# Two passes in place of three for the last feed-forward block's up slabs and the last gate slabs

## What was changed

The 22 up slabs of the last block and the last 4 gate slabs go through a new `packed_x_slab`: the last two refreshes of x store the 64 tokens' high and low parts side by side in 128 columns, and each 128 rows of weights take two matmuls of 512 columns in place of three. The result has high-row sums in 64 partitions and low-row sums in the other 64. ScalarE copies the bank to SBUF (`low_rows`), TensorE adds the lower rows to the upper ones in the bank with one matmul by a piece of the identity (`add_low_rows`), and then Silu or Sigmoid reads the whole sum. The up jobs use three banks in turn in place of two, a job's transpose comes one job later than before, and the down sums, the projection and the residual move to other banks. The last embedding works on 64 tokens in place of 66.

```diff
@@ -165,7 +165,10 @@
...
+        low_rows = nc.alloc_sbuf_tensor_at("low_rows", [P, QUADS, HALF], F32R, offset=normed_at)
...
+        PACKED_UP_BANK = (0, 1, 2)
+        FIRST_DOWN_BANKS, DOWN_BANKS = {"E": (4, 5), "M": (6, 7)}, {"M": (1, 3), "O": (3, 5)}
...
+        PLE_BANKS, GATE_BANKS = ((4, 5), (4, 1)), (0, 6)
+        PLE_GROUP = ("M", "O")
...
+        def high_cols(g):
+            return slice(AT[g], AT[g] + TOK[g]) if g != "O" else slice(0, OWN)
+        def x_high(k, g):
+            return x_hi[:, k, high_cols(g)]
+        def x_low(k, g):
+            return x_lo[:, k, high_cols(g)] if g != "O" else x_hi[:, k, OWN:2 * OWN]
...
+            def packed_ffn(layer, half):
+                n0, count = FIRST["up", layer, half], FJOBS * (2 * layer + half - 1)
+                def copy_low(j):
+                    act.wait_ge(slab_used, n0 + 2 * j + 2)
+                    nc.scalar.activation(low_rows[:, 0, :], bank[PACKED_UP_BANK[j % 3]][:, :], ACT.Copy).then_inc(up_copied, 1)
+                def silu(j):
+                    act.wait_ge(up_whole, j + 1)
+                    if j >= 2:
+                        act.wait_ge(inner_ready, count + j - 1)
+                    nc.scalar.activation(gate[0:OWN, j % 2, :], bank[PACKED_UP_BANK[j % 3]][0:OWN, 0:256],
+                                         ACT.Silu).then_inc(silu_ready, 1)
+                def inner_high(j):
+                    act.wait_ge(inner_turned, count + j + 1)
+                    dst, _, src = inner_places(layer, half, j)
+                    nc.scalar.activation(dst, src, ACT.Copy).then_inc(inner_hi, 1)
+                for j in range(FJOBS + 1):
+                    if j > 0:
+                        copy_low(j - 1)
+                    split_to(n0 + 2 * j + 3)
+                    if j > 0:
+                        silu(j - 1)
+                    if j > 1:
+                        inner_high(j - 2)
+                    split_to(n0 + 2 * j + 4)
+                split_to(FIRST["down", layer, half] + 4)
+                inner_high(FJOBS - 1)
+                split_to(FIRST["down", layer, half] + 8)
+                warm(ACT.Sqrt)
...
+                n0, n, packed = FIRST["ple_gate", layer], TOK[PLE_GROUP[layer]], PLE_GROUP[layer] == "O"
                 for h in range(QUADS):
                     split_to(n0 + 2 * h + 3)
                     act.wait_ge(slab_used, n0 + 2 * h + 2)
-                    nc.scalar.activation(ple_s[0:MAIN, h * HALF:(h + 1) * HALF], bank[(0, 6)[h]][0:MAIN, :],
+                    if packed:
+                        nc.scalar.activation(low_rows[:, h, :], bank[GATE_BANKS[h]][:, :], ACT.Copy).then_inc(gate_copied, 1)
+                        act.wait_ge(gate_whole, h + 1)
+                    nc.scalar.activation(ple_s[0:n, h * HALF:(h + 1) * HALF], bank[GATE_BANKS[h]][0:n, :],
                                          ACT.Sigmoid).then_inc(sig_ready, 1)
...
+            def packed_ffn(layer, half):
...
+                def product(j):
+                    if j >= 2:
+                        dve.wait_ge(inner_turned, count + j - 1)
+                    dve.wait_ge(silu_ready, count + j + 1)
+                    nc.vector.scalar_tensor_tensor(out=inner[0:OWN, j % 2, :], in0=gate[0:OWN, j % 2, :],
+                                                   scalar=FFN_SCALE, in1=bank[PACKED_UP_BANK[j % 3]][0:OWN, 256:512],
+                                                   op0=ALU.mult, op1=ALU.mult).then_inc(inner_ready, 1)
+                def inner_low(j):
+                    dve.wait_ge(inner_hi, count + j + 1)
+                    high, dst, src = inner_places(layer, half, j)
+                    low(dst, src, high, inner_lo)
+                for j in range(FJOBS + 1):
+                    split_to(n0 + 2 * j + 3)
+                    if j > 0:
+                        product(j - 1)
+                    split_to(n0 + 2 * j + 4)
+                    if j > 1:
+                        inner_low(j - 2)
+                split_to(FIRST["down", layer, half] + 4)
+                inner_low(FJOBS - 1)
...
+            def two_passes(out, packed, high, n, c, start, stop):
+                def weights_high():
+                    return nc.tensor.matmul(out[:, :], packed, w_hi[:, n % RING, c], start=start, stop=stop)
+                def weights_low():
+                    return nc.tensor.matmul(out[0:OWN, :], high, w_lo[SLOT[n]][:, c], start=False, stop=False)
+                for product in ((weights_high, weights_low) if start else (weights_low, weights_high)):
+                    last = product()
+                return last
+            def x_pack(k):
+                return x_parts[:, k, 0, 0:2 * OWN]
+            def packed_x_slab(n, s, b, refresh=None):
+                pe.wait_ge(lo_ready, n + 1)
+                for kk in range(PER):
+                    k = s * PER + kk
+                    h = k // PER
+                    if refresh is not None and h == 0 and k % 2 == 0:
+                        pe.wait_ge(x_hi_ready["O"][h], 2 * refresh - 1 + k // 2)
+                        pe.wait_ge(x_lo_ready["O"][h], 2 * refresh - 1 + k // 2)
+                    elif refresh is not None and k % PER == 0:
+                        pe.wait_ge(x_hi_ready["O"][h], refresh)
+                        pe.wait_ge(x_lo_ready["O"][h], refresh)
+                    last = two_passes(bank[b], x_pack(k), x_parts[:, k, 0, 0:OWN], n, slice(kk * HALF, (kk + 1) * HALF), k == 0, k == DT - 1)
+                last.then_inc(slab_used, 1)
+            def add_low_rows(b, i, signal):
+                nc.tensor.matmul(bank[b][0:OWN, :], ident_r[:, OWN:2 * OWN], low_rows[:, i, :],
+                                 start=False, stop=True,
+                                 skip_group_check=True).then_inc(signal, 1)
+            def add_packed_x(banks):
+                for k in range(DT):
+                    nc.tensor.matmul(bank[banks[k // PER]][:, (k % PER) * P:(k % PER + 1) * P], x_pack(k), ident_r[:, :],
+                                     start=False, stop=False)
...
+            def packed_ffn(layer, half, refresh):
+                n0, down0, count = FIRST["up", layer, half], FIRST["down", layer, half], FJOBS * (2 * layer + half - 1)
+                def make_whole(j):
+                    pe.wait_ge(up_copied, j + 1)
+                    add_low_rows(PACKED_UP_BANK[j % 3], 0, up_whole)
+                def turn_inner(j):
+                    pe.wait_ge(inner_ready, count + j + 1)
+                    if j >= 1:
+                        pe.wait_ge(inner_lo, count + j)
+                    for kk in range(2):
+                        last = turn(bank[TURN_BANK][:, kk * MAIN + HALO:(kk + 1) * MAIN],
+                                    inner[0:OWN, j % 2, kk * P:(kk + 1) * P], OWN)
+                    last.then_inc(inner_turned, 1)
+                for j in range(FJOBS):
+                    if j >= 3:
+                        pe.wait_ge(inner_ready, count + j - 2)
+                    packed_x_slab(n0 + 2 * j, 0, PACKED_UP_BANK[j % 3], refresh if j == 0 else None)
+                    if j > 0:
+                        make_whole(j - 1)
+                    if j > 1:
+                        turn_inner(j - 2)
+                    packed_x_slab(n0 + 2 * j + 1, 1, PACKED_UP_BANK[j % 3], refresh if j == 0 else None)
+                for d in range(FT // 2):
+                    pe.wait_ge(inner_lo, count + d + 1)
+                    packed_slab(down0 + d, d, FT // 2, DOWN_BANKS["O"])
+                    if d == 0:
+                        make_whole(FJOBS - 1)
+                        turn_inner(FJOBS - 2)
+                        add_packed_x(DOWN_BANKS["O"])
+                    if d == 2:
+                        turn_inner(FJOBS - 1)
...
+                def make_whole(h):
+                    pe.wait_ge(gate_copied, h + 1)
+                    add_low_rows(GATE_BANKS[h], h, gate_whole)
+                if g == "O":
+                    packed_x_slab(n0, 0, GATE_BANKS[0], X_OF[layer, 2])
+                    packed_x_slab(n0 + 1, 1, GATE_BANKS[0], X_OF[layer, 2])
+                    packed_x_slab(n0 + 2, 0, GATE_BANKS[1])
+                    make_whole(0)
+                    packed_x_slab(n0 + 3, 1, GATE_BANKS[1])
+                    turn_added(0)
+                    make_whole(1)
+                else:
+                    x_job(n0, {"M": GATE_BANKS[0]}, X_OF[layer, 2])
+                    x_job(n0 + 2, {"M": GATE_BANKS[1]}, between=lambda: turn_added(0))
```

More of the change, by code:

```diff
@@ L167, in build_program @@
                        for t in (wide_low, wide))
-        normed = {g: sb(f"normed_{g}", [P, D]) for g in "EM"}
+        normed_at = place("normed_E_space", D)
+        normed = {"E": nc.alloc_sbuf_tensor_at("normed_E", [P, D], F32, offset=normed_at), "M": sb("normed_M", [P, D])}
+        low_rows = nc.alloc_sbuf_tensor_at("low_rows", [P, QUADS, HALF], F32R, offset=normed_at)
         stats6 = {g: sb(f"stats6_{g}", [P, 2, 6]) for g in "EM"}
```

(51 more changed lines are left out.)

## The computation

```python
def swiglu(x, w_gate, w_up, w_down):
    return (jax.nn.silu(x @ w_gate) * (x @ w_up)) @ w_down
...
ff2 = swiglu(x, ffn_w_gate[i, 1], ffn_w_up[i, 1], ffn_w_down[i, 1])   # 1024 -> 2816 -> 1024
x = layer_norm(ALPHA * x + 0.5 * ff2, ln_g[i, 2], ln_b[i, 2])
x = x + (p[i] @ ple_w_proj[i]) * jax.nn.sigmoid(x @ ple_w_gate[i])
```

## The kernel as it stood

| | before |
|---|---|
| median of 3 runs | 625.47 us (623.34 to 626.0) |
| the profiled execution: its time | 624.11 us |
| its span on the slowest core (core 3) | 622.3 us |
| TensorE busy | 595.0 us (96%) |
| VectorE busy | 493.2 us (79%) |
| ScalarE busy | 414.7 us (67%) |
| weights read | 179.31 MB, 289 GB/s over the span |
| granted TensorE clock, mean of a core | 0.996 to 0.999 |

### Its profile

The page is one execution under the profiler, slowest core; times in us unless marked ns, Lnnn a source line. Parts: engine busy times, 40 slices in busy tenths (PEclk is TensorE's granted clock), DMA queues, the critical chain, the costliest instruction groups (busy, mean ns, idle before and its releaser), DMA issues.

```text
span 622.3 us, 7921 instructions; the slowest of 8 cores (618.9 to 622.3 us)
## 1 busy us (share of the span) xinstructions
PE 595.0 (96%) x3120; PEld 421.1 (68%) x3120; DVE 493.2 (79%) x523; ACT 414.7 (67%) x468; POOL 8.8 (1%) x14
## 2 busy tenths in 40 slices
PE   2999999999999989999999899999999999999997
PEld 2999999977767757556656555656575575566564
DVE  3578877754367878888888898989789999888995
ACT  4666666543348767777875877777767577777963
POOL 1002000000000010000000000000000000000000
PEclk9999999999999999999999999999999999999999
DMA  8999999845549964999999999999999999999910
GB/s 205 321 299 311 331 330 335 298 140 203 186 153 302 331 227 153 323 322 334 341 343 345 321 319 332 344 343 340 321 339 344 340 339 344 323 338 339 333 66 18
DMA packets 27973, 180.09 MB, mean 289 GB/s; under 512 B 4893, under 2 KB 5215, under 8 KB 6561
## 3 DMA queue, kind: packets, MB, share of 16 engines
q1 hardware_dynamic: 27937, 179.59, 86.3%
HBM read 179.31 MB, written 0.26 MB: 289 GB/s over the span
## 4 chain that ended last, share of the span: by engine, by line
PE 81%; DVE 10%; ACT 3%; DMA 3%; SPq 1%; issue 1%; DVEq 0%; ACTq 0%
PE bank L1092 20%; PE bank L1094 20%; PE bank L1093 20%; PE bank L1232 10%; DVE w_lo L710 7%; PE bank L1234 4%; PE bank L1264 3%; DMA raw<-weights 3%; PE bank L1178 2%; ACT w_hi L435 2%; PE bank L1127 1%; SPq L363 1%; PE bank L1303 0%; ACT L440 0%; SPq L375 0%
## 5 line engine op out<-in xcount | busy, mean ns | idle before, releaser
L710 DVE TENSOR_TENSOR w_lo<-raw,w_hi 128x2048 fp32r<-128x2048 f32 x167 | 377.2, 2287 | 61.1 <-ACT w_hi L435 60.9
L435 ACT ACTIVATE w_hi<-raw 128x2048 fp32r<-128x2048 f32 x167 | 313.1, 1910 | 43.8 <-PE bank L1094 39.4
L1092 PE MATMUL bank<-w_hi,x_parts 128*66 128x512 f32 (+3 forms) x392 | 153.6, 392 | 1.0 <-DVE w_lo L710 0.8
L1094 PE MATMUL bank<-w_hi,x_parts 128*66 128x512 f32 (+3 forms) x392 | 152.6, 389 | 0.0
L1093 PE MATMUL bank<-w_lo,x_parts 128*66 128x512 f32 (+3 forms) x392 | 152.6, 389 | 0.0
L1232 PE MATMUL bank<-x_parts,w_hi 128*128 128x388 f32 x352 | 107.4, 374 | 12.6 <-DVE w_lo L715 11.4
L1234 PE MATMUL bank<-x_parts,w_lo 128*128 128x194 f32 x352 | 91.0, 258 | 0.0
L1092 PEld LDWEIGHTS bank<-w_hi,x_parts 128*66 128x66 f32 (+1 forms) x392 | 54.6, 139 | 34.7 <-DVE w_lo L710 2.5
L1094 PEld LDWEIGHTS bank<-w_hi,x_parts 128*66 128x66 f32 (+1 forms) x392 | 54.2, 138 | 35.1
L1232 PEld LDWEIGHTS bank<-x_parts,w_hi 128*128 128x128 f32 x352 | 68.5, 195 | 13.5 <-issue 10.2
L1093 PEld LDWEIGHTS bank<-w_lo,x_parts 128*66 128x66 f32 (+1 forms) x392 | 54.4, 139 | 30.9
(11 more groups left out here) (165 smaller groups left out, 484.6 us busy)
## 6 DMA issues: line engine op xcount, KB each, us to landing
raw<-weights SPq DMA_DIRECT2D x167, 1024.0 KB, 16.0
raw<-weights SPq DMA_DIRECT2D x4, 256.0 KB, 8.9
raw<-weights SPq DMA_DIRECT2D x2, 512.0 KB, 9.2
x<-xT SPq DMA_DIRECT2D x2, 388.0 KB, 6.6
sgu_gain<-sgu_gb SPq DMA_DIRECT2D x1, 512.0 KB
spatial_E<-sgu_wT SPq DMA_DIRECT2D x1, 264.0 KB
outT<-x SPq DMA_DIRECT2D x2, 128.0 KB, 2.0
spatial_M<-sgu_wT SPq DMA_DIRECT2D x1, 136.1 KB
```

The lines of the kernel that those rows point to most:

```text
L435: nc.scalar.activation(w_hi[:, n % RING, :], raw[SLOT[n]][:, :], ACT.Copy).then_inc(hi_ready, 1)
L710: nc.vector.tensor_tensor(w_lo[SLOT[n]][:, :], raw[SLOT[n]][:, :], w_hi[:, s, :].bitcast(F32), ALU.subtract).then_inc(lo_ready, 1)
L1092: nc.tensor.matmul(out, a_hi, w_hi[:, n % RING, c], start=start, stop=False)
L1094: return nc.tensor.matmul(out, a_lo, w_hi[:, n % RING, c], start=False, stop=stop)
```

## On the chip

The kernel now needs 0.72% less time.

| | before | after |
|---|---|---|
| median of 5 runs each | 623.65 us | 619.72 us (619.38 to 620.61) |
| ratio after to before, 95% interval | | 0.9928 (0.9912 to 0.9944) |
| the profiled execution: its time | 624.11 us | 619.38 us |
| its span on the slowest core | 622.3 us | 617.5 us (core 0) |
| TensorE, VectorE, ScalarE busy | 595.0, 493.2, 414.7 us | 580.2, 493.2, 421.0 us |

What follows compares the result with a forecast made beforehand. The prediction took TensorE as the bound of the last block's up slabs before the change and VectorE after it. From 625.5 us it took 4.5 ahead of the norm and 2.3 at the gates: about 618.7 us, range 614.0 to 624.0.

Steps and rivals of the forecast that it cites:

- TensorE bounds the up slabs, and the third pass is what to take away: Last block's up slabs: TensorE never pauses, 15.00 of 15 us; the change takes 8 matmuls, 1.8 us, from each of 11 jobs.
- The loads, full at 338 GB/s, do not end the wait: Last block's up slabs: DMA engines are full at 338 GB/s, but loads run several slabs ahead of the splits.
- VectorE becomes the limit at once, with 5.35 us a job: Up slabs: VectorE keeps two splits, a product and a low part, 5.27 us a job, about 5.35 with handovers.
- ScalarE's 5.1 us a job: Up slabs: ScalarE needs 2 x 1.91 us, a copy of about 0.60 and two small ones, some 5.1 us a job.
- The copy's 0.60 us: Up slabs: ScalarE's new copy takes about 0.60 us, like the 64-row activation of 512.
- The forecast's sentence on how it could end slower: Up jobs: copy, addition and Silu not hidden; 0.9 us exposed makes 6.2 us a job, about 629 us; slower, chance 0.10.
- About 4.5 us ahead of the norm, from 0.25 us a job and VectorE's idle time: Ahead of the last norm: about 0.25 us a job stays, 3 us; idle time caps at about 7 us; 4.5 taken.
- VectorE's idle time caps the gain ahead of the norm at about 7 us: Ahead of the last norm: VectorE's remaining idle time, 1.87 of 15 us, limits the gain to about 7 us.
- Gates 2.3 us net: Last gate slabs: 16 matmuls, 3.7 us, go; a 0.60 us copy and an adding matmul with waits come; 2.3 us net.
- The 3.7 us of matmuls: Last gate slabs: the 16 matmuls that go away, 3.7 us, lie on the path to the end.

## Review

### Why the prediction was about right, and where its reasons were not

The forecast was 618.7 us, from 4.5 us ahead of the last norm and 2.3 us at the gates. The kernel took 619.72 us against 623.65 us. That the time came within 1.0 us is partly luck: the forecast started from 625.5 us, the median of three runs, 1.8 us above the median of five. The gain was forecast at 6.8 us and is 3.9 us by the medians, 4.5 us by the ratio. Main cause: TensorE was the limit of the last block's up slabs; two passes took it off the path, and the stretch from the idle products ahead of the block to the last norm fell from 94.1 to 90.6 us (mean of the cores). It fell no further because each job's transposes must wait until VectorE has emptied the one PSUM bank that they share. With two banks for them the same stretch takes 85.9 us, and the kernel has a ratio of 0.9861 to the one before (the change: 0.9928).

- **TensorE bounds the up slabs, and the third pass is what to take away.** Right. With three passes put back in the up slabs, all else as changed, the ratio was 1.0034. With transposes over 66 rows as well, as in the kernel before, it was 0.9998, and the stretch took 94.5 us. The change against that kernel is worth 4 us in the stretch.
- **The loads, full at 338 GB/s, do not end the wait.** Right. The traffic stays at 336 GB/s in the up slabs after the change. With VectorE's splits of the up slabs shortened and the same loads, the kernel had a ratio of 0.9842 to the one before.
- **VectorE becomes the limit at once, with 5.35 us a job.** This step failed. In the chain a job takes 5.10 us, and VectorE is busy 36.41 of 38.00 us. The limit is a round trip: low part (0.21 us in the chain), transposes (0.32), ScalarE's high part and split (1.92), VectorE's split (2.29), next low part, with some 0.36 us of handovers between them. Its links are put one behind the other by the lists of the engines, and the single bank closes the ring. Making the changed kernel's transposes over 66 rows left the stretch at 90.5 us, so their cost is not what holds it. With two banks VectorE is busy 38.00 of 38.00 us at 4.93 us a job. The forecast had added durations; VectorE's splits follow each other at 2.20 us, not at 2.29, so its real list is shorter than the sum. The busy time read before the change had said so: 13.13 of 15 us is 4.97 us in a job of 5.68 us. ScalarE's 5.1 us a job was too long in the same way: with VectorE's splits shortened a job took 4.57 us, and the chain ran through ScalarE's list. (The copy's 0.60 us was read from an activation over 66 rows, not 64; the copies took 0.59 us.) The forecast's sentence on how it could end slower had named just this wait, with "a few tenths of slack"; it had none.
- **About 4.5 us ahead of the norm, from 0.25 us a job and VectorE's idle time.** The size came out near, at 3.5 us, but for other reasons. A steady job gained 0.58 us (5.68 us before, 5.10 after), more than double the forecast. Part went back at the ends. At the opening TensorE stands still for 2.6 us ahead of the second job's transposes; on five of the eight cores the granted clock falls behind that pause, and against two banks the opening costs 0 to 2.1 us by core, 0.7 us in the mean. Behind the up slabs ScalarE waits 3.0 us for the last job's transposes, which come only after the third down slab, and VectorE lacks 2.4 us. (With two banks ScalarE waits 2.9 us there too, but VectorE still has splits to make.)
- **VectorE's idle time caps the gain ahead of the norm at about 7 us.** A little low: 1.87 of 15 us, over eleven jobs of 5.68 us, makes 7.8 us, and with two banks 8.2 us came out (94.1 to 85.9 us).
- **Gates 2.3 us net.** This term was mis-sized: 0.7 us (21.9 to 21.2 us from the last norm on). The 3.7 us of matmuls were not all on the path: the last gate slab's high part is made only after a table load and the other splits, so its low part is ready 15.5 us after the norm's first sum (609.31 - 593.77), and TensorE waits for it. Its last product ends 1.9 us earlier, not 3.7. From there to the last addition it took 2.3 us and takes 3.7 us, with copy and addition. With three passes put back at the gates alone the tail was 22.2 us.

What stays open: 0.4 us of the stretch (94.5 against 94.1 us with three passes and 66-row transposes). And how the 4.7 us that the second bank gives divide (1.5 us in the steady jobs, 2.4 us at the end, 0.7 us at the opening) was read from the traces, not tried by itself.

### What to carry to other kernels

When the busiest engine gets a third less to do, don't take the next busiest engine's list for the new step: follow one buffer around all engines, in the order of their lists, and see which wait closes the ring. A PSUM bank that was free in time at 5.7 us a job was the limit at 5.1; a second one took 4.7 us out of the stretch, where the change itself had taken 3.5. And size a saving at the end of a kernel by when the last operands are ready, not by the matmuls that go away.

### What the runs showed of the hardware

**Transposes over 64 rows between matmuls over 128.** Two of them and the matmul behind them take 0.27 + 0.37 us in the chain, against 0.12 + 0.24 us over 66 rows; in the record of the kernel with three passes put back, weight loading stands idle for 0.41 us ahead of the 64-row transposes, until the matmul ahead is nearly done, where the load of a matmul over 128 rows overlaps the matmul ahead. Over 11 jobs, with TensorE as the limit, 66 rows in place of 64 were worth 2.6 us. In the changed kernel, matmuls over 128 rows with 64 and with 128 columns alternate 0.23 us apart, so a change of columns shows no such loss. The Trainium skill, "TensorEngine Tiling (Array Packing)", section Tiling Modes (Available Configurations and Key Properties), says that changing the tiling mode drains TensorE, and lists 64 rows as a mode of its own. The trace fits a drain where the number of rows changes, 0.28 us for the pair and the matmul behind it, but no run shows the mode itself.

**A pause of 2.6 us and the clock.** The changed kernel takes between 89.8 us (three of the cores) and 91.9 us (core 5) from the idle products to the last norm. All pause alike ahead of the second job's transposes (2.61 us on core 1, 2.62 us on core 5). But in the 7 us from the end of that pause core 1 is granted the full clock, and core 5 a mean of 0.54, so mostly the lower of the two levels, 1.2 GHz, with matmuls 0.43 us apart in place of 0.23. Core 1 and then core 5:

```profile
528.60:535.60 7.00, 6.22 (x28) 4.17 (x29) 6.92 (x5) 6.13 (x7) 0.00 (x0) 1.00 0.99 315
```

```profile
526.00:533.00 7.00, 6.88 (x19) 4.54 (x19) 5.35 (x5) 4.48 (x4) 0.00 (x0) 0.54 1.03 320
```

VectorE loses 1.6 us more there on core 5 (5.35 against 6.92 us busy), most of the 2.1 us by which the two cores differ. With two banks for the transposes the pause is gone and all cores take 85.9 us. Why the clock falls on some cores and not on others after the same pause, no run here shows.
